# Two more buffers for the first pair's expert chunks, and a new order of their loads

### What does this kernel compute?

```python
merged = g_ssd * (y_ssd @ w_branch_ssd) + g_mlp * (y_mlp @ w_branch_mlp)
h = x + merged @ w_out
hf = rmsnorm(h, norm_ffn).reshape(bsz * l, D_MODEL)
h = h + moe_ffn(hf, w_router, b_router, w_gu, b_gu, w_down, b_down).reshape(bsz, l, D_MODEL)
...
# moe_ffn: logits -> top 4 of 32 -> softmax gates; for each expert and its rows xb:
    gu = xb @ w_gu[e] + b_gu[e]              # w_gu[e]: 1024 x 2048
    glu = jnp.minimum(gu[:, 0::2], SWIGLU_LIMIT)
    lin = jnp.clip(gu[:, 1::2], -SWIGLU_LIMIT, SWIGLU_LIMIT)
    act = glu * jax.nn.sigmoid(SWIGLU_ALPHA * glu) * (lin + 1)
    return act @ w_down[e] + b_down[e]       # w_down[e]: 1024 x 1024
```

### Which lines change?

Two buffers of 2 MB, `early_a` and `early_b`, are laid over memory that the first pair needs only later (`nl_row`, `ye_hi`, `ye_lo` among others for the one, `actT` and `swi` for the other); other tiles are moved in the memory plan to make room. In the first pair alone, chunk 4 goes to `early_b`, chunk 5 to `early_a`, and the others to slots by a table. Chunks 0, 1, 6, 7 and 4 are loaded once `merged` stands, 2 and 3 at `USED_MIXER`, 5 when the router's transposed logits are done, and 8 to 11 as the slots of 0 to 3 come free. From the second pair on, slots and waits are as before. The final norm's gain row (`nl_row`, broadcast, 512 KB in SBUF) is loaded when chunks 0 to 5 are used.

```diff
--- before.py
+++ after.py
@@ -56,7 +56,7 @@
 MOE_RING = 6
 MIX_RING = 4
 DT_COLS = KD * H + P - H
-EARLY = 4
+FIRST_SLOTS = (2, 3, 4, 5, "b", "a", 0, 1, 2, 3, 4, 5)
 ROUTER_LOADS = 16 * (2 + 2 * KD)
 LEVELS = (T - 1) // CAP
 MAX_EXTRA = T * TOPK // (CAP + 1)
@@ -191,13 +191,13 @@
         vw_row = after(D)
 
         yT = place(base, PAIRS, T)
-        hn_hi = after_r(KD, T)
         csout = after(DI // G + 2 * N)
         raw = after(2, SPAN + DB * STEP)
         acc = after(2, T)
         pack = after(CG, STATE_ROWS)
         xsT = [after(4, T) for _ in range(2)]
         bcT = [after(2, T) for _ in range(2)]
+        hn_hi = after_r(KD, T)
         off = after(T - P)
         cbm = after(T)
         btok = after(3, P)
@@ -217,7 +217,7 @@
         ysum = after(T)
         ssd_top = top[0]
 
-        csin = place(base + 8448, CONV)
+        csin = place(base + PAIRS * T, CONV)
         junk = after(D)
         wsT = place(vec_start + 2 * DB * N, GH, P)
         ws_in = after(GH, P)
@@ -240,12 +240,12 @@
         samehalf = after(4)
         assert ssd_top <= tail, ssd_top
 
-        mergedT = place(base + PAIRS * T + KD * T, KD, T)
-        gate_s = after(2, T)
-        gate_m = after(2, T)
+        mergedT = place(base + PAIRS * T + 480, KD, T)
         part_s = after(2, T)
         part_m = after(2, T)
         rstd_row = after(T)
+        gate_s = place(top[0] + 184, 2, T)
+        gate_m = after(2, T)
         mlp_hi = place(vec_start, KD, T, parts=True)
         y_hi = after_r(PAIRS, T)
         hn_lo = place(0, KD, T, parts=True)
@@ -270,8 +270,13 @@
         hT = turned_memory.enter_context(nc.sbuf_tensor("hT", [P, KD, T], F32))
         turned_memory.close()
         hs_hi = sb("hs_hi", [P, 3, D], BF16)
+        early_memory = ExitStack()
+        early_a = early_memory.enter_context(nc.sbuf_tensor("early_a", [P, 2 * SLOT], F32))
+        early_memory.close()
         sb("turned_rest", [P, 1024])
         nl_row = sb("nl_row", [P, D])
+        ye_hi = sb("ye_hi", [P, D], F32R)
+        ye_lo = sb("ye_lo", [P, D], F32R)
         routing = sb("routing", [P, 1840])
         cursor = [0]
 
@@ -309,10 +314,11 @@
         takeT = sb("takeT", [P, 3 * P], F32R)
         sb("to_merged", [P, 464])
         xe = sb("xe", [P, KD, P])
+        take = sb("take", [P, 3, P], BF16)
+        early_memory = ExitStack()
+        early_b = early_memory.enter_context(nc.sbuf_tensor("early_b", [P, 2 * SLOT], F32))
+        early_memory.close()
         actT = sb("actT", [P, KD, P])
-        ye_hi = sb("ye_hi", [P, D], F32R)
-        ye_lo = sb("ye_lo", [P, D], F32R)
-        take = sb("take", [P, 3, P], BF16)
         swi = sb("swi", [P, 3, 4, FF // 4])
         glu, lin, sig = swi[:, 0], swi[:, 1], swi[:, 2]
         lin_row = lin.rearrange("p a b -> p (a b)")
@@ -332,6 +338,7 @@
 
 
         slot_full = [sem(f"slot_full{i}") for i in range(MIX_RING + MOE_RING)]
+        early_full = {"a": sem("early_a_full"), "b": sem("early_b_full")}
         chunk_used = sem("chunk_used")
         x_in = sem("x_in")
         rows_in = sem("rows_in")
@@ -447,17 +454,27 @@
             n = AT[c]
             pe.wait_ge(slot_full[n % MIX_RING], full_at[n])
 
-        filled += [0] * MOE_RING
-
-        def moe_slot(c):
-
-            i = c % MOE_RING
+        filled += [-16, -16, 0, 0, 0, 0]
+
+        def moe_slot(c, first=False):
+
+            i = FIRST_SLOTS[c] if first else c % MOE_RING
+            if i in ("a", "b"):
+                return early_a[:, :] if i == "a" else early_b[:, :]
             at = (4, 0, 2)[i % 3]
             two = ring_b[:, 2 * i:2 * i + 2, :] if i < 3 else ring[:, at:at + 2, :]
             return two.rearrange("p a b -> p (a b)")
 
-        def pair_chunk_ready(pe, n, c, more16):
-
+        def first_full(c):
+
+            i = FIRST_SLOTS[c]
+            return early_full[i] if i in ("a", "b") else slot_full[MIX_RING + i]
+
+        def pair_chunk_ready(pe, n, c, more16, first=False):
+
+            if first:
+                pe.wait_ge(first_full(c), 16 * (FIRST_SLOTS[:c + 1].count(FIRST_SLOTS[c])))
+                return
             s = sem_of(c)
             count = n * 32 + (filled[s] + 16 * (c // MOE_RING + 1))
             pe.wait_ge(slot_full[s], count if more16 is None else more16 + count)
@@ -528,9 +545,9 @@
                 for dst, src in parts_of(*c):
                     sp.dma_start(dst, src).then_inc(slot_full[n % MIX_RING], 16)
 
-            def load_chunk(c, e, j):
-
-                dst, full = moe_slot(c), slot_full[sem_of(c)]
+            def load_chunk(c, e, j, first=False):
+
+                dst, full = moe_slot(c, first), first_full(c) if first else slot_full[sem_of(c)]
                 if j < GU_CHUNKS:
                     sp.dma_start(dst, gu_t[j][:, bass.ds(e, 1), :].rearrange("p e n -> p (e n)")
                                  ).then_inc(full, 16)
@@ -544,12 +561,16 @@
             sp.wait_ge(s_fin_out[0], 16 * PAIRS // 2)
             sp.wait_ge(s_fin_out[1], 16 * PAIRS // 2)
             sp.wait_ge(cs_out, 64 * G)
-            for c in range(PAIR_CHUNKS):
-                if c == EARLY:
-                    sp.wait_ge(chunk_used, USED_MIXER)
-                elif c >= MOE_RING:
-                    sp.wait_ge(chunk_used, USED_MIXER + c - MOE_RING + 1)
-                load_chunk(c, c % 2, c // 2)
+            for c in (0, 1, 6, 7, 4):
+                load_chunk(c, c % 2, c // 2, first=True)
+            sp.wait_ge(chunk_used, USED_MIXER)
+            for c in (2, 3):
+                load_chunk(c, c % 2, c // 2, first=True)
+            sp.wait_ge(S["lgT_psum"], 3)
+            load_chunk(5, 1, 2, first=True)
+            for c in range(8, PAIR_CHUNKS):
+                sp.wait_ge(chunk_used, USED_MIXER + c - 8 + 1)
+                load_chunk(c, c % 2, c // 2, first=True)
 
             def load_pair(n):
                 for c in range(PAIR_CHUNKS):
@@ -764,7 +785,6 @@
             pool.sem_inc(S["bgu_parts_ready"], 1)
 
             pool.wait_ge(S["merged"], 8)
-            pool.dma_start(nl_row[:], norm_final.partition_broadcast(P)).then_inc(moe_in, 16)
             for i in range(4):
                 link(pool.tensor_copy(stacked[E * i:E * i + E, :], ident[E * i:E * i + E, E * i:E * i + E]))
                 link(pool.memset(levels[E * i:E * i + E, :], float(CAP + CAP * i)))
@@ -772,6 +792,7 @@
             link(pool.tensor_copy(numbers, places[:, 0:1].bitcast(I32)))
             link(pool.tensor_copy(ones_bf[:], ones[:]))
             pool.tensor_copy(before_bf[:], before[:]).then_inc(S["moe_consts"], 1)
+            pool.wait_ge(chunk_used, USED_MIXER)
             link(pool.memset(takeT[:, T:].bitcast(F32), 0.0))
             pool.sem_inc(S["kept_used"], 1)
 
@@ -789,6 +810,8 @@
             pool.tensor_copy(kept[0:NS, 2, :], take_first[0:NS, 2, :]).then_inc(S["kept_ready"], 1)
             pool.wait_ge(S["parts_rest"], 6)
             link(pool.memset(takeT_extra[:, T:], 0.0))
+            pool.wait_ge(chunk_used, USED_MIXER + 6)
+            pool.dma_start(nl_row[:], norm_final.partition_broadcast(P)).then_inc(moe_in, 16)
             with pool.Fori(1, HALF + 1) as n:
                 keep(n)
             pool.wait_ge(S["work_ready"], 1)
@@ -1306,11 +1329,11 @@
                         pe.wait_ge(S["xe_ready"], 2 * n + (j // 4 + 1))
                     if k == 0:
                         for h in range(2):
-                            pair_chunk_ready(pe, n, 2 * i + h, more16)
+                            pair_chunk_ready(pe, n, 2 * i + h, more16, first)
                     for q in range(4):
                         for h in range(2):
                             mm = pe.matmul(bank[q][side(h), :], xe[:, j, side(h)],
-                                           moe_slot(2 * i + h)[:, 2 * FF * k + 512 * q:2 * FF * k + 512 * q + 512],
+                                           moe_slot(2 * i + h, first)[:, 2 * FF * k + 512 * q:2 * FF * k + 512 * q + 512],
                                            start=False, stop=(j == KD - 1))
                             if q == 3 and k == GU_ROWS - 1:
                                 mm.then_inc(chunk_used, 1)
@@ -1354,14 +1377,14 @@
                     j, k = f // DOWN_ROWS, f % DOWN_ROWS
                     if k == 0:
                         for h in range(2):
-                            pair_chunk_ready(pe, n, 2 * (GU_CHUNKS + j) + h, more16)
+                            pair_chunk_ready(pe, n, 2 * (GU_CHUNKS + j) + h, more16, first)
                     if f % 4 == 0:
                         pe.wait_ge(S["at_ready"], 2 * n + (f // 4 + 1))
                     if f == 0 and first:
                         pe.wait_ge(S["gates3_ready"], 1)
                     for half in range(2):
                         for h in range(2):
-                            w = moe_slot(2 * (GU_CHUNKS + j) + h)
+                            w = moe_slot(2 * (GU_CHUNKS + j) + h, first)
```

### Where does the old version spend its time?

One profiled execution on the slowest core, in us unless ns is written; L12 is line 12 of the kernel. 1 busy time (PEld: TensorE's weight loads), 2 busy tenths in 40 slices (PEclk: granted clock), 3 DMA queues, 4 the chain that ended last, 5 costly groups with the idle time before them and its releaser, 6 DMA issues.

```text
span 1580.0 us, 21964 instructions
## 1 busy us (share of the span) xinstructions
PE 1463.2 (93%) x8487; PEld 855.4 (54%) x8488; DVE 602.1 (38%) x1335; ACT 375.7 (24%) x626; POOL 201.1 (13%) x303
## 2 busy tenths in 40 slices
PE   5999999999999999999899999887999989999986
PEld 4988888888999654344344344342434434434432
DVE  4787777765753233131131131121213113113113
ACT  5556556654433051010010010000001001001002
POOL 4023434332860000000000000000000000000000
PEclk9999999999999999999999999998999999999998
DMA  6534444444454649999999999997999999999993
GB/s 219 161 114 125 134 131 140 138 143 138 142 163 136 264 173 377 429 427 428 429 428 428 428 429 428 429 428 330 389 427 428 429 428 430 427 429 428 428 429 141
DMA packets 123470, 495.85 MB, mean 314 GB/s; under 512 B 7204, under 2 KB 95324, under 8 KB 98008
## 3 DMA queue, kind: packets, MB, share of 16 engines
q1 hardware_dynamic: 85216, 471.74, 73.5%
q10 hardware_dynamic: 35888, 18.88, 4.1%
q0 software_dynamic: 2304, 4.40, 0.9%
HBM read 483.65 MB, written 11.34 MB: 313 GB/s over the span
## 4 chain that ended last, share of the span: by engine, by line
PE 60%; DMA 27%; DVE 7%; issue 2%; ACT 1%; SPq 1%; POOL 1%; DVEq 0%; ACTq 0%; POOLq 0%
DMA ring_b<-in_w_gu 27%; PE bank L1312 17%; PE bank L1365 9%; PE bank L1151 7%; PE bank L828 3%; PE bank L837 3%; PE bank L1265 3%; PE bank L809 3%; PE bank L1064 2%; PE bank L1166 2%; PE bank L833 2%; PE bank L1075 1%; PE bank L830 1%; DVE ring_r L1938 1%; DVE arena L2074 1%
## 5 line engine op out<-in xcount | busy, mean ns | idle before, releaser
L1312 PE MATMUL bank<-ring_b,xe 128*64 128x512 f32 x1280 | 353.1, 617 | 43.0 <-DMA ring_b<-in_w_gu 43.0
L1312 PEld LDWEIGHTS bank<-ring_b,xe 128*64 128x64 f32 x1280 | 116.3, 142 | 264.2 <-issue 263.7
L1312 PE MATMUL bank<-ring,xe 128*64 128x512 f32 x768 | 226.0, 594 | 5.8 <-DMA ring<-in_w_gu 5.6
L1365 PE MATMUL bank<-ring,actT 128*64 128x512 f32 x768 | 229.6, 599 | 0.0
L1485 ACT ACTIVATE swi<-swi 128x256 f32<-128x256 f32 x66 | 27.4, 416 | 569.0 <-DVE swi L2384 569.0
L2384 DVE TENSOR_SCALAR swi<-bank 128x256 f32<-128x256 f32 x64 | 27.2, 425 | 340.5 <-PE bank L1312 335.4
L1151 PE MATMUL bank<-rounded,ring_r 128*128 128x320 f32 x912 | 135.9, 310 | 1.0 <-DVE ring_r L2211 0.8
L1151 PEld LDWEIGHTS bank<-rounded,ring_r 128*128 128x128 f32 x912 | 134.8, 189 | 2.2 <-DVE ring_r L2211 2.0
L783 POOL TENSOR_TENSOR kept<-take 128x256 bf16<-128x256 bf16 x15 | 9.2, 613 | 873.4 <-PE bank L1347 873.4
L1365 PE MATMUL bank<-ring_b,actT 128*64 128x512 f32 x256 | 115.3, 604 | 4.3 <-ACT actT L1845 4.3
L1312 PEld LDWEIGHTS bank<-ring,xe 128*64 128x64 f32 x768 | 75.0, 137 | 77.3 <-issue 77.3
(11 more groups left out here) (353 smaller groups left out, 2025.9 us busy)
## 6 DMA issues: line engine op xcount, KB each, us to landing
ring_b<-in_w_gu SPq DMA_DIRECT2D x83, 2048.0 KB, 17.1
ring<-in_w_down SPq DMA_DIRECT2D x50, 2048.0 KB, 18.8
ring<-in_w_gu SPq DMA_DIRECT2D x49, 2048.0 KB, 17.1
ring<-in_w_in SPq DMA_DIRECT2D x32, 1024.0 KB, 5.3
ring_b<-in_w_down SPq DMA_DIRECT2D x16, 2048.0 KB, 14.8
arena<-in_state_ssm ACTq DMA_DIRECT2D x16, 512.0 KB, 4.6
out<-arena ACTq DMA_DIRECT2D x16, 512.0 KB, 3.5
ring<-in_w_branch_ssd SPq DMA_DIRECT2D x8, 1024.0 KB, 5.2
```

The source lines that it names most:

```text
L1312: mm = pe.matmul(bank[q][side(h), :], xe[:, j, side(h)], moe_slot(2 * i + h)[:, 2 * FF * k + 512 * q:2 * FF * k + 512 * q + 512], start=Fa ...
L1365: mm = pe.matmul(bank[4 + half][side(h), :], actT[:, f, side(h)], w[:, D * k + 512 * half:D * k + 512 * half + 512], start=False, stop=(f ...
```

### How fast was the old version?

| | |
|---|---|
| median time | 1576.0 us (lowest 1575.05) |
| profiled execution | 1581.75 us, span of its instructions 1580.0 us |
| TensorE busy (matmul) | 1463.2 us, 93% of the span |
| VectorE, ScalarE, GpSimd busy | 602.1, 375.7, 201.1 us |
| chain that ended last | PE 60%, DMA 27%, DVE 7% |
| mean granted TensorE clock | 0.977 |
| moved by DMA | 495.85 MB, 314 GB/s over the span |
| loads of expert chunks | 2048 KB each |

### What was expected?

The prediction took the expert-weight stream, DMA full at 428 GB/s, as the bound: 9.8 us of head start less 5 us of gaps gives 4.8 us net, hence 1571.3 us, between 1567.5 and 1575.0.

### What happened to the run time?

About level: a run takes 0.28% less time than it did.

Over 20 executions of each kernel the median fell from 1579.06 to 1575.05 us. The ratio of after to before is 0.9972, 95% interval [0.9964, 0.9980], or 4.4 us less (3.2 to 5.7): small, but clear of the noise. The 1576.0 us that stand above as the time before are the middle one of three executions. The long one is among these three, and the other two, 1575.05 and 1576.0 us, are the lowest of the 20; the larger sample put the same kernel 3 us higher.

The account below looks back on a forecast made before the run.

Parts of the forecast that it names:

- What bounds the stage: From about 640 us to the end, the expert-weight stream at 428 GB/s sets the pace; TensorE waits in every pair.
- The head start of 9.8 us: At 595.5 us, when first slots come free, eight chunks are in place of six: 2 x 4.9 us of stream.
- The first pair did not begin later: At the first pair: the extra early loads would not move its start.
- 5 us of it handed back in two gaps: Next pair's loads wait for slots: 2 us lost at 617, 3 us at 630; if 11 us in all, time 1577.
- the row fits there: The gain row moved later needs 0.5 MB, which was to fit the gaps at 617 and 630.
- 2 and 3 had been worked out: Idle DMA time: 2 us until the first pair's gate-up ends at 617, 3 us until the stream flows from 632.
- Net 4.8 us that stay to the end: Head start minus gaps, 9.8 - 5 = 4.8 us; TensorE, waiting for DMA in later pairs, keeps it to the end.

### Why was the prediction right, and where it missed?

**The main cause.** The kernel is 4.4 us faster because eight chunks of expert weights, in place of six, are loaded when TensorE frees its first slots, in time in which the DMA queues had stood idle: between 588 and 596 us, for one, they moved 11 GB/s before and 209 after. TensorE's waits for weights up to the extra experts fall from 24.7 to 21.1 us. With the new memory plan but the loads of before (and the final norm's gain row loaded behind pair 7), the gain is gone (ratio 1.0008, interval 0.9997 to 1.0019, against 0.9972 for the whole change).

**What bounds the stage: right.** The prediction had the stream of expert weights set the pace. From 640 to 1000 us it runs at 428 GB/s in both kernels. The Trainium skill, "DMA: Bandwidth & Descriptors", section "Bandwidth", has 425 GB/s for a 16 MB load by a single core, issued from GpSimd; the trace agrees, with 428 for loads of 2 MB issued from SyncE.

**The head start of 9.8 us: right.** Two chunks more, at 2.097 MB / 428 GB/s = 4.9 us each, are in place when the first slots come free, 7 us after the first gate-up matmul in both kernels. The last of the eight landed at 591.9 us, half a microsecond ahead of that moment. The first pair did not begin later for it.

**5 us of it handed back in two gaps: right in sum.** Right after the head start the queues run dry, because the next loads wait for slots that TensorE has yet to free. The trace shows 3.7 us of unused transfer between 613.85 and 630. The gain row, 0.52 MB or 1.2 us, is issued at 607.4 and in at 617.0 and takes its place in what would be gap; together up to 4.9 us. That the row fits there was right as well: with it moved behind pair 7 the unused transfer grew by 0.9 us to 4.6, and the time did not change measurably (0.9968 against 0.9972). In that kernel the two gaps stand alone, at 1.7 and 3.0 us, where 2 and 3 had been worked out.

**Net 4.8 us that stay to the end: right, a little high.** The stage from the first gate-up matmul to the extra experts became 4.0 us shorter, and the times say 4.4 (3.2 to 5.7), so the gain lasts to the end. Head start and gaps as measured would leave 4.9 us in the stage. The 0.9 us between are not accounted for; two kernels with the loads of before differ by 0.6 us in the same stage.

**The time itself: missed by a hair.** 1571.3 us was named and 1567.5 to 1575.0 as the range; the median is 1575.05. The step that failed is the starting point. 4.8 us were taken off 1576.0 (which makes 1571.2, not 1571.3), the median of three executions; over 20 the kernel before has 1579.06 us, and 4.8 us off that would be 1574.3. One of the three had taken 3689.57 us, so the median was the higher of two, and these two are the lowest of the 20. The profiled execution, 1581.75 us, had been a sign that they were low, and was passed over.

**The gaps were understood too narrowly.** They looked like two accidents of order, at 617 and 630 us, which a better order might avoid. They are the limit of the ring. As long as TensorE runs without waiting, it alone sets when slots come free, and the stream can't be more than six slots ahead. With both gaps filled by lending one slot more, 3.4 us of idle time came back one pair later, and the kernel was no faster (0.9976, against 0.9968 with the gaps and the gain row in the same place). For the same reason the second buffer is worth little: with one chunk of head start in place of two the ratio was 0.9981 and the stage 460.9 us against 460.2, a difference that these measurements don't resolve.

**What stays open.** How much a filled gap would bring by itself: the kernel that tried it was 1.4 us ahead at the start of its last gate-up step in its profiled execution, but that step ran at a lower clock, 1.7 us longer, and the times don't resolve one microsecond. Its 12 executions differ with the clock: the two at a mean granted clock of 0.983 took 1569.2 and 1569.3 us, the seven at 0.976 to 0.978 between 1575.1 and 1576.4. Whether filling the gaps itself makes the lower clock more frequent is not shown.

### What carries over to other kernels?

Loading more ahead of a stage that waits for DMA is worth the time of the extra bytes only until the ring behind it is full again. Follow the next loads to the matmul that frees their slots, and take off every stretch in which the stream gets there first; here that left 4.0 of 9.8 us. For effects this small, measure inside the trace, from an event ahead of the change to one behind it, compare the stage of two kernels that should not differ, and don't take the starting time from three executions.

### What was not expected of the hardware?

TensorE's granted clock can fall for single steps of a stage in which it waits for weights. After a wait of 2.7 us for a chunk, the same 32 matmuls took 7.09 us at a granted clock of 1.00 (the 2.4 GHz level throughout) in some kernels and 8.8 us at 0.81, a mean of the two levels, in others, with the same wait ahead. Single matmuls show the two levels: behind the wait of 6.0 us for chunks 4 and 5 in the kernel that held them back, they took 1.06 to 1.11 us at first and 0.59 after that.

Inside the stream such a step costs nothing, because TensorE would wait for the next chunk anyway. In the kernel after, the last gate-up step of a pair begins 58.7 us after that of the pair ahead, whether that one took 7.11 or 8.78 us:

```profile
778.55 7.11 PE bank L1335 x32
...
837.26 8.78 PE bank L1335 x32
...
895.98 8.78 PE bank L1335 x32
```

On the last step ahead of the extra experts, where TensorE's own chain begins to count, it costs its whole 1.7 us, more than the 0.7 us by which the stages with one and with two buffers filled ahead differ.
